# Modulation rows by TensorE in four column groups, in one stage with the set-up, the first norm and the attention projection

**Trace summary.** How to read it: one execution, slowest core, us unless ns; L and a number is a source line. 1 busy time by engine, 2 the same in 40 slices (tenths; PEclk the granted TensorE clock), 3 DMA queues, 4 the chain that set the end, 5 groups by cost and what they waited for, 6 DMA issues and landing times. The chain is left out here.

```text
span 1592.5 us, 14507 instructions
## 1 busy us (share of the span) xinstructions
PE 1252.4 (79%) x5327; PEld 931.8 (59%) x5327; DVE 1051.1 (66%) x1272; ACT 702.3 (44%) x842; POOL 219.6 (14%) x135
## 2 busy tenths in 40 slices
PE   5568978799695379999997079985964489999991
PEld 2356756456444357888885047743533478888871
DVE  5584864877523559988884556744534399898872
ACT  0332132445202056777874233324112267777761
POOL 0076252211000211000100111100001100010000
PEclk9788989689796589999998579977986699999995
DMA  7363463405004468999991738632006589999932
GB/s 271 115 221 109 147 230 122 170 14 212 3 1 173 192 242 341 398 420 409 418 399 41 253 133 290 242 118 70 1 4 235 209 324 413 414 417 415 406 156 106
DMA packets 78536, 352.38 MB, mean 221 GB/s; under 512 B 8880, under 2 KB 13104, under 8 KB 66176
## 3 DMA queue, kind: packets, MB, share of 16 engines
q1 hardware_dynamic: 62848, 294.72, 47.9%
q0 software_dynamic: 10944, 39.87, 6.7%
q10 hardware_dynamic: 4672, 16.84, 2.6%
HBM read 326.71 MB, written 24.71 MB: 221 GB/s over the span
## 5 line engine op out<-in xcount | busy, mean ns | idle before, releaser
L1349 PE MATMUL ps<-upper_split,low_split 128*128 128x512 f32 x1536 | 380.8, 401 | 17.3 <-DVE low_split L1485 12.5
L1349 PEld LDWEIGHTS ps<-upper_split,low_split 128*128 128x128 f32 x1536 | 294.4, 194 | 81.8 <-DVE low_split L1485 14.7
L1475 DVE TENSOR_TENSOR upper_split<-upper,upper_split 128x2048 fp32r<-128x2048 f32 x96 | 215.2, 2287 | 17.6 <-ACT upper_split L1418 17.5
L1475 DVE TENSOR_TENSOR ring_split<-ring,upper_split 128x2048 fp32r<-128x2048 f32 x92 | 206.4, 2286 | 18.2 <-ACT upper_split L1418 18.1
L1418 ACT ACTIVATE upper_split<-upper 128x2048 fp32r<-128x2048 f32 x96 | 178.6, 1908 | 61.5 <-PE ps L1349 52.1
L1418 ACT ACTIVATE upper_split<-ring 128x2048 fp32r<-128x2048 f32 x92 | 171.1, 1908 | 64.1 <-PE ps L1349 64.1
L504 PE MATMUL ps<-upper_split 128*128 128x512 f32 x576 | 146.1, 413 | 33.4 <-POOL upper_split L555 31.9
L504 PEld LDWEIGHTS ps<-upper_split 128*128 128x128 f32 x576 | 112.6, 197 | 63.9 <-POOL upper_split L555 24.7
L555 POOL TENSOR_TENSOR upper_split<-ring,upper_split 128x512 fp32r<-128x512 f32 x48 | 97.4, 2058 | 149.3 <-ACT upper_split L518 149.3
L1157 POOL DMA_INDIRECT low<-h_rows,keep x32 | 51.6, 1611 | 456.4 <-PE ps L1378 429.1
L1739 PE MATMUL ps<-upper_split 128*128 128x512 f32 x432 | 103.0, 397 | 0.0
(11 more groups left out here) (249 smaller groups left out, 1695.6 us busy)
## 6 DMA issues: line engine op xcount, KB each, us to landing
ring<-moe_w SPq DMA_DIRECT2D x48, 2048.0 KB, 10.4
upper<-moe_w SPq DMA_DIRECT2D x48, 2048.0 KB, 10.6
ring<-w_mod SPq DMA_DIRECT2D x16, 2048.0 KB
expert_rows<-low ACTq DMA_DIRECT2D x32, 512.0 KB, 10.0
ring<-w_mod POOLq DMA_DIRECT2D x16, 1024.0 KB, 6.1
ring<-att_w_in SPq DMA_DIRECT2D x6, 2048.0 KB
ring<-gla_w_in SPq DMA_DIRECT2D x6, 2048.0 KB
upper<-mod_rows SPq DMA_DIRECT2D x3, 1536.0 KB, 9.1
```

What stands on the lines that cost most here:

```text
L1349: ins = pe.matmul(ps[:, bank, :], tokens[:, part, k * P:(k + 1) * P], high[:, piece * HALF:(piece + 1) * HALF], start=(part == 0 and first ...
L1475: dve.tensor_tensor(low_slot(T, m)[:, at], raw_slot(T, m)[:, at], high_slot(T, m)[:, at].bitcast(F32), ALU.subtract).then_inc(w_low, 1)
```

**Timings so far.**

| what | value |
| --- | --- |
| time, median of 3 runs | 1589.74 us (1589.37 to 1590.57) |
| profiled execution, its own time | 1594.4 us |
| its span in the trace | 1592.5 us |
| TensorE, weight loads | 1252.4 us (79%), 931.8 us (59%) |
| VectorE, ScalarE, GpSimd | 1051.1 us (66%), 702.3 us (44%), 219.6 us (14%) |
| mean granted clock of TensorE | 0.863 |
| read from and written to DRAM | 326.71 MB and 24.71 MB |

**Task.**

```python
def rmsnorm(x, g):
    y = x * lax.rsqrt(jnp.mean(x * x, axis=-1, keepdims=True) + EPS)
    return y * g

for i in range(2):                       # w_mod[i]: 1024 x 6144
    mx = jax.nn.silu(c) @ w_mod[i] + b_mod[i]
    mc = jax.nn.silu(c_ctx) @ w_mod[i] + b_mod[i]
    sh1x, sc1x, g1x, sh2x, sc2x, g2x = jnp.split(mx[:, None, :], 6, axis=-1)
    sh1c, sc1c, g1c, sh2c, sc2c, g2c = jnp.split(mc[None, None, :], 6, axis=-1)
    hx = rmsnorm(x, norm_g[i, 0]) * (1.0 + sc1x) + sh1x
    hc = rmsnorm(ctx, norm_g[i, 0]) * (1.0 + sc1c) + sh1c
    ...                                  # layer 0: h @ w_in (1024 x 3072), rope, attention, h @ w_out
```

**Modification.** Set-up, the first modulation, the first norm and the projection become one stage. `w_mod` of layer 0 is loaded in 12 quarters of 256 x 2048 elements (2 MB) and multiplied on TensorE: the silu of both vectors stands in 2 of 32 weight columns, the other 30 are zero, and four column groups of 32 write four blocks of 512 results to the same PSUM bank at partitions 0, 32, 64 and 96. Four quarters make one group of 2048 results. Group 0 gives shift and scale of the first norm; four small matmuls turn it into columns, which are applied to the already turned tokens as one multiply-add with a scalar for each partition. Groups 1 and 2 are taken between steps of the projection, and group 0 of layer 1 in the attention stage. The low part of the weights moves from GpSimd to VectorE. The products for modulation on VectorE in both stages are gone; the GLA stage keeps its own sums.

```diff
+K_COLS, K_GCOL = 424, 456
 HI = MOD + 10 * D
 END = 53200
...
+def load_quarter(T, sp, i, group, q, at, landed):
+    rows, cols = slice(2 * P * q, 2 * P * (q + 1)), slice(GROUP * group, GROUP * (group + 1))
+    sp.dma_start(T.f(at, 2, GROUP), T.t["w_mod"][i][rows, cols].rearrange("(s p) n -> p s n", p=P)).then_inc(landed, 16)
+def load_bias(T, engine, i, group, landed):
+    engine.dma_start(T.f(BIAS, GROUP)[0:1], T.t["b_mod"][i:i + 1, GROUP * group:GROUP * (group + 1)]).then_inc(landed, 16)
+def multiply_quarter(T, pe, bank, q, at):
+    ps, w, spread = T.ps, T.f(at, 2, GROUP), T.f(SPREAD, KD, 32)
+    ones, bias = T.f(KEEP + K_ONE, P), T.f(BIAS, GROUP)
+    if q == 0:
+        for g in range(4):
+            pe.matmul(ps[32 * g:32 * g + 32, bank, :], ones[0:1, 0:32], bias[0:1, g * HALF:(g + 1) * HALF], start=True, stop=False)
+    for s in range(2):
+        for g in range(4):
+            ins = pe.matmul(ps[32 * g:32 * g + 32, bank, :], spread[:, 2 * q + s, :], w[:, s, g * HALF:(g + 1) * HALF],
+                            start=False, stop=(q == 3 and s == 1))
+    return ins
+def store_rows_of_group(T, engine, part, i, group, stored):
+    rows = T.mod_dram.rearrange("a (r n) -> (a r) n", n=HALF)
+    for g in range(4):
+        at = 4 * group + g + (16 if i == 0 else 0)
+        engine.dma_start(rows[at:at + 13:12, :], part[32 * g:32 * g + 2, :]).then_inc(stored, 16)
...
+    quarter_at = (RING + CH, RING + 2 * CH, MOD, MOD + CH) + (RING + 2 * CH,) * 8
+    quarter_after = {(0, 6): 4, (1, 2): 5, (1, 6): 6, (2, 4): 7, (3, 1): 8, (3, 6): 9, (4, 4): 10, (5, 2): 11}
...
+                def quarter(m):
+                    if m >= 5:
+                        sp.wait_ge(quarter_used, m)
+                    load_quarter(T, sp, 0, m // 4, m % 4, quarter_at[m], quarter_landed[m if m < 4 else 1])
+                def chunk(c):
+                    if c >= 2:
+                        sp.wait_ge(w_low, KD * (c - 1))
+                    sp.dma_start(raw(c), t["att_w_in"][0][:, c * HALF:(c + 1) * HALF].rearrange("(k p) n -> p k n", p=P)).then_inc(in_landed[c % 2], 16)
+                for b, name in enumerate(("x", "ctx")):
+                    sp.dma_start(X[:, 2 * b:2 * b + 2, :], t[name][0].rearrange("(t p) d -> p t d", p=P)).then_inc(x_landed[b], 16)
+                    quarter(b)
+                quarter(2)
+                quarter(3)
+                half = D // 2
+                first = t["att_w_in"][0][:, 0:HALF]
+                sp.dma_start(raw(0)[:, 0:KD // 2, :], first[0:half, :].rearrange("(k p) n -> p k n", p=P)).then_inc(first_landed, 16)
+                sp.dma_start(raw(0)[:, KD // 2:KD, :], first[half:D, :].rearrange("(k p) n -> p k n", p=P)).then_inc(in_landed[0], 16)
+                sp.wait_ge(quarter_used, 1)
+                chunk(1)
+                load_bias(T, sp, 0, 1, bias_landed)
+                sp.wait_ge(quarter_used, 2)
+                quarter(4)
+                for to, name in ((rope_r, "k_rope"), (cos, "k_cos"), (sin, "k_sin")):
+                    sp.dma_start(to, t[name]).then_inc(tab_landed, 16)
                 sp.dma_start(lp, t["att_lambda"].partition_broadcast(P)).then_inc(tab_landed, 16)
-                T.load_chunks(sp, ATTENTION_SUMS[1], used)
-                sp.wait_ge(tab_landed, 64)
+                sp.dma_start(f(KEEP + K_IOTA, NE), t["k_iota16"].partition_broadcast(P)).then_inc(late_landed, 16)
+                sp.dma_start(f(KEEP + K_TOK, NT), t["k_token"]).then_inc(late_landed, 16)
+                sp.dma_start(f(KEEP + K_RBIAS, NE), t["router_bias"].partition_broadcast(P)).then_inc(late_landed, 16)
+                chunk(2)
+                quarter(5)
+                load_bias(T, sp, 0, 2, bias_landed)
+                chunk(3)
+                quarter(6)
+                quarter(7)
+                chunk(4)
+                quarter(8)
+                chunk(5)
+                for m in (9, 10, 11):
+                    quarter(m)
...
+                def turn(n):
+                    pe.wait_ge(xn_ready, n + 1)
+                    if n >= 2:
+                        pe.wait_ge(xn_evac, n - 1)
+                    for k in range(KD):
+                        ins = pe.transpose(ps[:, 2 * (n % 2) + k // 4, (k % 4) * P:(k % 4 + 1) * P], xn[:, n, k * P:(k + 1) * P], ident)
+                    ins.then_inc(xn_psum, 1)
+                def quarter(m):
+                    quarter_wait(pe, m)
+                    if m % 4 == 0:
+                        pe.wait_ge(bias_landed, 16 * (m // 4 + 1))
+                    if m == 8:
+                        pe.wait_ge(part_ready, 2)
+                    multiply_quarter(T, pe, MODULATION, m % 4, quarter_at[m]).then_inc(quarter_used, 1)
...
+                pe.wait_ge(spread_ready, 1)
+                pe.wait_ge(id_landed, 32)
+                for b in range(2):
+                    quarter(b)
+                    turn(2 * b)
+                    turn(2 * b + 1)
+                quarter(2)
+                quarter(3)
+                pe.wait_ge(part_ready, 1)
+                for b in range(4):
+                    ins = pe.matmul(ps[:, 7, 8 * b:8 * b + 8], part[:, b * P:(b + 1) * P],
+                                    ident.rearrange("p (g r) -> p g r", r=32)[:, :, 0:2], start=True, stop=True)
+                ins.then_inc(cols_psum, 1)
+                pe.wait_ge(xn_evac, NT)
                 parts = ((0, 0), (1, 0), (0, 1))
                 for c in range(6):
                     for k in range(KD):
                         pe.wait_ge(w_low, KD * c + k + 1)
+                        if c == 0:
+                            pe.wait_ge(h_low, k + 1)
...
+                        if (c, k) in quarter_after:
+                            quarter(quarter_after[c, k])
...
+                for b in range(2):
+                    act.wait_ge(x_landed[b], 16)
+                    for n in (2 * b, 2 * b + 1):
+                        act.activation(xn[:, n, :], X[:, n, :], ACT.Square, accum_out=ss[:, n:n + 1]).then_inc(ss_ready, 1)
+                    act.wait_ge(var_ready, b + 1)
+                    act.activation(rstd[:, 2 * b:2 * b + 2], ss[:, 2 * b:2 * b + 2], ACT.Sqrt).then_inc(std_ready, 1)
+                    for n in (2 * b, 2 * b + 1):
+                        evacuate(n)
+                def keep(m):
+                    act.wait_ge(quarter_used, 4 * (m + 1))
+                    if m >= 2:
+                        act.wait_ge(row_stored, 64 * (m - 1))
+                    act.activation(part, ps[:, MODULATION, :], ACT.Copy).then_inc(part_ready, 1)
+                    if m >= 1:
+                        act.wait_ge(part_ready, m + 1)
+                        store_rows_of_group(T, act, part, 0, m, row_stored)
...
+                keep(0)
                 for k in range(KD):
+                    act.wait_ge(h_ready, k + 1)
+                    act.activation(hT[:, 0, k, :], xnT[:, k, :], ACT.Copy).then_inc(h_high, 1)
                     high(0, k)
                 for c in range(6):
-                    for i in total_at.get(KD * c + 1, ()):
-                        keep(i)
                     for k in range(KD):
                         if k == KD - 1:
                             act.wait_ge(w_used, KD * (c + 1))
@@ -540,42 +551,45 @@
                                 act.activation(to, ps[:, g, :], ACT.Copy).then_inc(proj_evac, 1)
                         if c < 5:
                             high(c + 1, k)
-                        for i in total_at.get(KD * c + k, ()) if k > 1 else ():
-                            keep(i)
-                for r in range(2):
-                    act.wait_ge(row_stored[r], 16 * (len(items) // 2))
+                        if (c, k) == (2, 5):
+                            keep(1)
+                        if (c, k) == (5, 3):
+                            keep(2)
...
-            @block.gpsimd
-            def _(pool):
-                for c in range(6):
-                    for k in range(KD):
-                        pool.wait_ge(w_high, KD * c + k + 1)
-                        pool.tensor_tensor(w[:, 1, k, :], T.chunk(("in", 0, c))[:, k, :], w[:, 0, k, :].bitcast(F32),
-                                           ALU.subtract).then_inc(w_low, 1)
...
+                for b in range(2):
+                    pair = slice(2 * b, 2 * b + 2)
+                    dve.wait_ge(ss_ready, 2 * b + 2)
+                    dve.tensor_scalar(ss[:, pair], ss[:, pair], 1.0 / D, EPS, ALU.mult, ALU.add).then_inc(var_ready, 1)
+                    dve.wait_ge(std_ready, b + 1)
+                    then(dve.reciprocal(rstd[:, pair], rstd[:, pair]))
+                    for n in (2 * b, 2 * b + 1):
+                        dve.tensor_scalar(xn[:, n, :], X[:, n, :], rstd[:, n:n + 1], None, ALU.mult).then_inc(xn_ready, 1)
+                dve.wait_ge(cols_psum, 1)
+                then(dve.tensor_copy(cols.rearrange("p v (g b) -> p v g b", b=4),
```

(113 more changed lines are left out.)

220 lines of the change are left out of this document (53 added, 167 removed).

**Estimate beforehand.** It took the kernel until the attention as bound in turn by loads, a chain of short stages, and in the projection VectorE and GpSimd. Gains of 48, 20 and 5 us sum to 73 us, giving about 1517 us, between 1498 and 1542.

**Outcome.** Faster: a run takes 4.6% less time than it did.

| | before | after |
| --- | --- | --- |
| median time | 1590.15 us (1589.37 to 1592.96, 4 runs) | 1516.53 us (1515.76 to 1518.27, 4 runs) |
| ratio, 95% interval | | 0.9536 (0.9519 to 0.9552) |
| profiled execution, its span | 1594.4 us, 1592.5 us | 1516.55 us, 1514.6 us |
| start to first matmul of the projection | 88.1 us | 38.25 us |
| from there to the first matmul of the attention | 186.7 us | 164.5 us |

The last four lines are read from the two traces. The first three of them give 49.9, 22.2 and 1.4 us, 73.5 us in sum, and the medians differ by 73.6 us. The 4.5 us of the last line are a difference of the two profiled executions: the stages there hold the same instructions, and the profiled execution of before took 4.2 us more than its median.

A forecast was written before the change was run, and what follows sets the result against it.

The forecast's parts named there:

- Front: Ahead of the projection: 10 MB landed by about 31 us plus 9 us of chain start it at 40 instead of 88: 48 us gained.
- Projection: Projection stage: matmuls 134 us, sums 18, evacuations about 5, low clock 5 make 162 us against 182: 20 us gained.
- 56.6 us: In the projection: TensorE idle time between first and last matmul said to end on the low part that GpSimd writes.
- The sums on TensorE: Modulation quarters within the projection's term: overlapping column groups make each quarter 2.2 us instead of 8.5 us, 18 us in all.
- strongest way to the other side: Modulation sums: column groups run serially, each of 16 quarters costs 8.5 us, some 85 us added, ending at 1602 us.
- Attention: Attention stage: VectorE loses 48 products and TensorE gets four quarters, counted as 5 us gained.

**Why the prediction was right, and where it missed.**

The prediction was 1517 us, with a range of 1498 to 1542 us; 1516.53 us were measured. It came from three terms: the front (all that lies ahead of the projection), the projection and the attention stage. The main cause of the gain is that the four column groups of TensorE work side by side: with the groups made to go one after another up to the attention stage, the kernel took 1585.86 us, 69.3 us more than the changed kernel and nearly as much as before.

**Front, 48 us predicted, 49.9 us measured.** The step was that the projection starts when 10 MB have landed, by 31 us, and a chain of 9 us is through, at 40 us in place of 88; 10.7 MB had moved by 29 us, and it starts at 38.25 us. In the kernel before, TensorE itself filled most of the front: the sums of the first modulation kept it busy from 17.5 to 55.1 us, 8.58 us for each 2 MB chunk from one row to the next:

```profile
29.18 7.03 PE L314 MATMUL ps<-ring,low 128*128 128x512 f32 x16
...
37.76 7.03 PE L314 MATMUL ps<-ring,low 128*128 128x512 f32 x16
```

Two parts of the change carry the gain of the front, and each was taken away alone. With weights of 128 columns, so that the four groups ran one after another, the projection started at 59.5 us, 21.3 us later. With the norm and the turning of the tokens put behind the modulation, it started at 52.6 us, 14.3 us later. If the two simply add, which no run tried, 14 us are left of the 49.9 us, and they have no run of their own. In the trace before, 4.9 us of this stretch are TensorE waiting for the tables of the projection stage to land, from 83.2 us, when the first low part was done, to 88.1 us; the changed kernel does not wait for them there. The same stretch also held three ends of stages and a load of the norm's weights that began only there.

**Projection, 20 us predicted, 22.2 us measured: the size was right, but the cause was named only in part.** The prediction said that the stage was bound by VectorE and GpSimd, with 56.6 us of TensorE's idle time ending on the low part, and counted the move of the low part to VectorE together with the end of the products. The 56.6 us were misread: they add the idle time of the weight loads (24.7 us) to that of the matmuls (31.9 us), and 9.7 us of the latter lie ahead of the first matmul and ended when small tables had landed. 22.2 us remain inside the stage; the sum of the prediction did not use the 56.6 us.

The move is worth nothing: with the low part back on GpSimd the kernel took 1511.96 us, and its ratio to before cannot be told from that of the changed kernel. What counts is that VectorE's products are gone. In the trace before, a GpSimd subtraction that mostly takes 1.29 us once spans 23.55 us and once 8.30 us beside unbroken VectorE products, and TensorE stalls behind them for 10.9 and 11.3 us. Some 4 us of the second stall are a chunk of the projection's weights `w_in` that landed late, at 206.5 us; it had been asked for at 194.2 us, behind a chunk of modulation weights whose slot the products had just released. These two stalls are gone in the changed kernel: TensorE's idle time from the first matmul of the projection to the attention falls from 28.2 to 7.6 us. That the stalls sum to just the 22.2 us of the stage is partly chance, since smaller terms cancel: the projection's matmuls were busy 138.7 us in place of 146.1 us at a higher granted clock (0.99 in place of 0.91), while the sums cost TensorE 16.9 us (eight quarters of 1.86 us and two biases of 1.0 us) in place of 11.8 us (nine of 1.31 us).

With GpSimd making the low part and 144 products put on VectorE whose results nothing uses, one subtraction spanned 33.8 us and the kernel took 1550.21 us, 38.3 us more than without them. Of these, 13.2 us are a wait of TensorE for a rotation that stood behind products, which is a matter of VectorE's own order and not of GpSimd, and which the kernel before did not have.

The Trainium skill, in "SBUF — State Buffer", section "SBUF: two separate sides", says that GpSimd and VectorE share a pair of ports as "an exclusive lock, not a bandwidth split", that a VectorE instruction with two SBUF inputs takes part in it against a GpSimd operation that reads SBUF, and that whichever starts first has the pair for that whole instruction. The products have two SBUF inputs, so a held GpSimd agrees with such a lock. The length of the hold does not follow from a lock for one instruction, and there the measurement decides: the 23.55 and 33.8 us each cover more than 30 products, 0.66 us apart, and in other stretches beside products a subtraction took 1.3 to 1.8 us. That the ports are the cause is thus argued, while that the products are the cause is shown.

**The sums on TensorE, a part of the projection's term: 2.2 us a quarter predicted, 1.86 us measured.** A quarter is a 2 MB piece of the modulation weights. Its price was estimated from two groups of 64 columns in the later GLA stage, where four records took 0.58 us in place of 1.06 us; it carried over to four groups of 32. With weights of 128 columns, so that the groups went one after another, a quarter took 6.5 to 8.0 us. With such quarters the kernel took 1585.86 us, 69.3 us more: 21.3 us in the front and 47.0 us in the projection. So the overlap of the column groups is the main cause of the measured outcome. It is what makes it possible to take the products from VectorE without handing the time to TensorE. The prediction named this as its strongest way to the other side, at 1602 us, which put 8.5 us on a serial quarter and assumed serial groups in the attention as well. The Trainium skill, in "TensorE: Matmul & The Clock Gate", Part 3, puts three such tiles of 32 columns at 2.38 times the rate of one; here four of them, on float32, gave 6.47 / 1.86 = 3.5 times or more, against the same products with weights of 128 columns.

**Attention, 5 us predicted, 1.4 us measured: this is the step that failed.** It said that VectorE's relief of 48 products would gain more than the four quarters on TensorE cost. The stage takes 138.9 us before and 137.5 us after. Without 42 of the products it took 136.3 us before, so the products were worth only 2.6 us, though VectorE was busy 28.6 us less; most of them lay in its slack. Even the 2.6 us may be too much, since the granted clock of that stretch was 0.87 in this run and 0.83 before. Without the quarters it took 132.1 us after, so these cost 5.4 us, at a granted clock of 0.85 in both. From before to the stage with neither there are 6.8 us; the 4.2 us beyond the products would be the six sums on TensorE, their copies and their stores, which were not taken away alone. The relief of 6.8 us and the 5.4 us given back leave 1.4 us. All these are single executions, and with its quarters the stage took 137.1 to 138.0 us in five traces, so the gain is anything from 0.9 to 1.8 us, and far from 5 us.

The 3.6 us too many there were made up by the 1.9 and 2.2 us too few in the other two terms, so it is luck that the sum is closer than its parts.

**What to carry to other kernels.**

A product with few rows, as a vector times a matrix, need not go to VectorE to spare TensorE: in four column groups of 32 a 2 MB piece of weights cost 1.9 us of TensorE, where it had cost 16 VectorE products of some 0.8 us. Before an engine is called too slow in a trace, look at the longest of its instructions beside the median: one of 23.55 us against 1.29 us says that something else holds it up, and the engine that runs without a gap beside it is the first suspect. And a chain that depends on small inputs, here the norm, belongs under the loads of the large ones; that order alone was worth 14.6 us.

**What the runs showed of the hardware that was not expected.**

- Beside products of VectorE, GpSimd was sometimes hardly slowed and sometimes held up altogether. With 144 products on VectorE whose results nothing uses, subtractions between 70 and 91 us took 1.28 to 1.75 us while VectorE made 35 products in 30.56 us (0.87 us each); from 166.8 us on, one subtraction spanned 33.78 us while VectorE made product after product (42 in 27.91 us, 0.66 us each). A held subtraction ended about 1.1 us after the last product of the unbroken row: at 124.4 us after 123.3 us, and at 215.6 us after 214.4 us, in the kernel before, and at 200.6 us after 199.3 us in that run with unused products, where one short VectorE instruction came in between. What decides between the two was not tried.
- Four column groups of 32 cost hardly more than one full-width matmul: 16 records took 1.86 us, and the weight loads came four at a time, 0.13 us for four, every 0.43 us. One record of a float32 matmul with 512 columns had the same pitch of 0.43 us in the modulation stage before.
- In the merged stage the granted clock stood at 0.99 over the 164.5 us of the projection, where it was 0.91 over the 186.7 us before. It fell to 0.66 between 35 and 45 us, behind a stretch in which TensorE waited for the modulated tokens, and was 1.00 from 45 us on, although the eight quarters were added.
